# Expert chunks of a two-layer encoder: fold and transposes on 128 rows, the rests by TensorE and ScalarE

**Profile.** How to read it: one execution, slowest core, us unless ns; L and a number is a source line. 1 busy time by engine, 2 the same in 40 slices (tenths; PEclk the granted TensorE clock), 3 DMA queues, 4 the chain that set the end, 5 groups by cost and what they waited for, 6 DMA issues and landing times.

```text
span 1318.9 us, 16197 instructions
## 1 busy us (share of the span) xinstructions
PE 1272.7 (96%) x6018; PEld 975.9 (74%) x6018; DVE 1137.3 (86%) x1038; ACT 967.0 (73%) x998; POOL 66.5 (5%) x49
## 2 busy tenths in 40 slices
PE   9998999999998999999999999999999999999995
PEld 7886888888966776777777777777777777777653
DVE  6676644468788999999999999999999999999997
ACT  5665433346767788888888888888888888888884
POOL 2000510005100010000000000000000000000000
PEclk8998999998999999999999999999999999999998
DMA  9733565554244899999999999999999999999992
GB/s 350 284 127 124 191 216 185 189 189 155 101 160 161 322 360 416 366 389 402 408 419 412 384 394 377 400 411 415 398 387 380 390 405 421 409 393 404 414 404 79
DMA packets 59765, 421.78 MB, mean 320 GB/s; under 512 B 6896, under 2 KB 7056, under 8 KB 9504
## 3 DMA queue, kind: packets, MB, share of 16 engines
q1 hardware_dynamic: 57440, 413.16, 79.8%
q0 software_dynamic: 1856, 7.37, 1.6%
q10 hardware_dynamic: 384, 0.13, 0.1%
HBM read 418.02 MB, written 2.62 MB: 319 GB/s over the span
## 4 chain that ended last, share of the span: by engine, by line
PE 80%; DVE 8%; ACT 6%; DMA 4%; issue 2%; POOL 0%; SPq 0%; POOLq 0%; ACTq 0%; DVEq 0%
PE ps L1646 18%; PE ps L1648 16%; PE ps L1647 16%; PE ps L1883 6%; PE ps L1885 6%; DVE rest L1024 4%; PE ps L1938 3%; ACT head L624 3%; PE ps L1940 3%; DMA stage<-units 2%; PE ps L1892 2%; PE ps L1908 1%; PE ps L1899 1%; DMA rel_bias_by_distance<-rb_rows 1%; DMA bias<-rel_bias_by_distance 1%
## 5 line engine op out<-in xcount | busy, mean ns | idle before, releaser
L1024 DVE TENSOR_TENSOR rest<-stage,head 128x2048 fp32r<-128x2048 f32 x391 | 898.3, 2323 | 27.6 <-ACT head L624 27.4
L624 ACT ACTIVATE head<-stage 128x2048 fp32r<-128x2048 f32 x391 | 740.5, 1912 | 47.0 <-PE ps L1648 30.6
L1646 PE MATMUL ps<-head,hT_head 128*128 128x512 f32 x312 | 127.6, 409 | 0.0
L1648 PE MATMUL ps<-head,hT_rest 128*128 128x512 f32 x312 | 121.9, 391 | 0.0
L1647 PE MATMUL ps<-rest,hT_head 128*128 128x512 f32 x312 | 121.8, 391 | 0.0
L1646 PE MATMUL ps<-head,xT_head 128*128 128x512 f32 x240 | 95.6, 398 | 1.6 <-DVE xT_rest L1211 1.0
L1647 PE MATMUL ps<-rest,xT_head 128*128 128x512 f32 x240 | 94.2, 393 | 0.0
L1648 PE MATMUL ps<-head,xT_rest 128*128 128x512 f32 x240 | 94.2, 392 | 0.0
L692 ACT ACTIVATE hT_head<-ps 128x256 fp32r<-128x256 f32 (+1 forms) x67 | 27.9, 416 | 90.1 <-PE ps L1908 88.8
L1646 PE MATMUL ps<-head,xg_odd 128*128 128x512 f32 x224 | 90.8, 405 | 0.0
L1883 PE MATMUL ps<-head,xg_odd 128*128 128x512 f32 x224 | 90.5, 404 | 0.0
(11 more groups left out here) (287 smaller groups left out, 2030.5 us busy)
## 6 DMA issues: line engine op xcount, KB each, us to landing
stage<-units SPq DMA_DIRECT2D x391, 1024.0 KB, 7.1
ln_rows<-ln_g POOLq DMA_DIRECT2D x4, 512.0 KB, 6.9
ln_rows<-ln_b POOLq DMA_DIRECT2D x4, 512.0 KB, 9.0
rel_bias_by_distance<-rb_rows POOLq DMA_DIRECT2D x1, 1536.0 KB, 12.1
xT_in<-x_channels SPq DMA_DIRECT2D x2, 512.0 KB, 7.1
xa<-x SPq DMA_DIRECT2D x1, 1024.0 KB, 22.1
bias<-rel_bias_by_distance POOLq DMA_DIRECT2D x1, 1024.0 KB, 11.5
out<-xa SPq DMA_DIRECT2D x4, 256.0 KB, 2.0
```

The lines of the kernel that those rows point to most:

```text
L624: act.activation(head_of(k), stage[:, k % STAGE_SLOTS, :], ACT.Copy).then_inc(head_ready, 1)
L1024: dve.tensor_tensor(rest[:, k % STAGE_SLOTS, :], stage[:, k % STAGE_SLOTS, :], head_of(k).bitcast(F32), ALU.subtract).then_inc(rest_ready, 1)
L1646: pe.matmul(dst, lhs_head, rhs_head, start=start, stop=False, skip_group_check=True)
L1648: return pe.matmul(dst, lhs_rest, rhs_head, start=False, stop=stop, skip_group_check=True)
```

**Old kernel.**

- median of 3 runs: 1319.97 us (1319.45 to 1322.99)
- profiled execution: 1320.72 us, its span 1318.9 us
- TensorE busy: 1272.7 us, 96%
- VectorE busy: 1137.3 us, 86%
- ScalarE busy: 967.0 us, 73%
- DMA: 421.78 MB, mean 320 GB/s
- mean granted TensorE clock: 0.986

**Computes.**

```python
def moe_swiglu(x, router_w, w_gate, w_up, w_down):
    xf = x.reshape(b * s, d)                                  # 256 x 1024
    logits = (xf @ router_w).astype(jnp.float32)
    top_vals, top_idx = lax.top_k(logits, TOP_K)              # 2 of 8
    top_w = jax.nn.softmax(top_vals, axis=-1)
    comb = jnp.sum(jax.nn.one_hot(top_idx, N_EXPERTS) * top_w[..., None], axis=1)
    out = jnp.zeros((b * s, d), jnp.float32)
    for e in range(N_EXPERTS):                                # w_gate, w_up 1024 x 3584; w_down 3584 x 1024
        ye = (silu(xf @ w_gate[e]) * (xf @ w_up[e])) @ w_down[e]
        out = out + comb[:, e:e + 1] * ye
    return out
```

**Patch.** The fold's operands now have 128 rows: `lower_half` keeps the lower half in its own partitions 64 to 127, zeros above (written once), and `ident_r` is the identity's right half, 128 x 64. The transposes of light chunks are those of heavy ones, on 128 rows. The rests of the turned product are no longer subtracted by VectorE: after gate and up's first half, TensorE adds (minus identity) x (heads) onto the turned product in PSUM, with 256 columns in a heavy chunk and 128 in a light one, and ScalarE evicts what is left. ScalarE makes one more weight head before that eviction, which stood after it in the order. The dense chunks are as before.

```diff
-        lower_half = order_tile("lower_half", [HALF_CAP, 2 * FC], F32R)
+        lower_half = order_tile("lower_half", [P, 2 * FC], F32R)
-        ident_r = sb("ident_r", [HALF_CAP, HALF_CAP], F32R)
+        ident_r = sb("ident_r", [P, HALF_CAP], F32R)
+        minus_ident = sb("minus_ident", [P, P], F32R)
...
-                act.activation(lower_half[:, :], ps[HALF_CAP:P, 0, :], ACT.Copy).then_inc(lower_taken, 1)
+                act.activation(lower_half[HALF_CAP:P, :], ps[HALF_CAP:P, 0, :], ACT.Copy).then_inc(lower_taken, 1)
...
+            def hT_left_over(again, c):
+
+                g = CHUNK_MOE + again * MOE_CHUNKS + c
+                n = HALF_CAP if light(again, c) else CAP
+                dst = turned_light(g)[:, :, HALF_CAP:CAP] if light(again, c) else turned_rest(g)[:, :, 0:CAP]
+                act.wait_ge(hT_left, again * MOE_CHUNKS + c + 1)
+                act.activation(dst, ps[:, 1, :].rearrange("p (k s) -> p k s", k=2)[:, :, 0:n], ACT.Copy
+                               ).then_inc(hT_ready, 1)
...
                     else:
                         hT_heads(g0 + c, 1, 1)
+                    if c < MOE_CHUNKS - 2:
+                        split(k0 + 3 * c + 6)
+                    hT_left_over(again, c)
...
                     if c < MOE_CHUNKS - 2:
-                        split(k0 + 3 * c + 6)
                         split(k0 + 3 * c + 7)
...
-            act.activation(ident_r[:, :], ident[0:HALF_CAP, 0:HALF_CAP], ACT.Copy).then_inc(ident_rounded, 1)
+            act.activation(ident_r[:, :], ident[:, HALF_CAP:P], ACT.Copy).then_inc(ident_rounded, 1)
+            act.activation(minus_ident[:, :], ident[:, :], ACT.Copy, scale=-1.0).then_inc(ident_rounded, 1)
...
-            def hT_light_rests(g):
-
-                dve.wait_ge(hT_h, g + 1)
-                dve.tensor_tensor(turned_light(g)[:, :, HALF_CAP:CAP],
-                                  ps[:, 1, :].rearrange("p (k s) -> p k s", k=2)[:, :, 0:HALF_CAP],
-                                  turned_light(g)[:, :, 0:HALF_CAP].bitcast(F32), ALU.subtract).then_inc(hT_ready, 1)
...
                     counts()
+                    dve.memset(lower_half[0:HALF_CAP, :].bitcast(F32), 0.0).then_inc(lower_cleared, 1)
                     weights()
...
-                    if light(again, c):
-                        hT_light_rests(g0 + c)
-                    else:
-                        hT_rests(g0 + c, 1, 1)
...
-            def turn_hidden_light(g):
+            def turn_hidden_heavy(g):
 
                 pe.wait_ge(hid_ready, gated_count(g))
                 for f in range(2):
-                    last = pe.transpose(ps[:, 1, f * SEQ:f * SEQ + HALF_CAP], hid[0:HALF_CAP, 0, f * P:(f + 1) * P],
-                                        ident[0:HALF_CAP, 0:HALF_CAP])
+                    last = pe.matmul(ps[:, 1, f * SEQ:f * SEQ + P], hid[:, 0, f * P:(f + 1) * P], ident[:, :],
+                                     is_transpose=True, start=(f == 0), stop=False, skip_group_check=True)
                 last.then_inc(hT_ps, 1)
+
+            def subtract_heads(g, n):
+
+                pe.wait_ge(hT_h, g + 1)
+                pe.matmul(ps[:, 1, :].rearrange("p (k s) -> p k s", k=2)[:, :, 0:n], minus_ident[:, :],
+                          turned_head(g)[:, :, 0:n], start=False, stop=True, skip_group_check=True
+                          ).then_inc(hT_left, 1)
...
-                    if light(again, c):
-                        turn_hidden_light(g0 + c)
-                    else:
-                        turn_hidden(g0 + c, 1, 1)
+                    turn_hidden_heavy(g0 + c)
+                    if last:
+                        subtract_heads(g0 + c, HALF_CAP if light(again, c) else CAP)
...
                                 gate_up(k0 + 3 * c + 2 + half, half, *x_of(c + 1))
+                            if half == 0:
+                                subtract_heads(g0 + c, HALF_CAP if light(again, c) else CAP)
```

More of the change, by code:

```diff
@@ L314, in build @@
         scattered, added, returned = sem("scattered"), sem("added"), sem("returned")
+        lower_cleared = sem("lower_cleared")
+        hT_left = sem("hT_left")
         ident_rounded, lower_taken, folded = sem("ident_rounded"), sem("lower_taken"), sem("folded")
@@ L1889, in fold @@
             def fold(c):
+                pe.wait_ge(lower_cleared, 1)
                 pe.wait_ge(lower_taken, light_count(c))
@@ L2162, in experts @@
                     pe.wait_ge(count_taken, 1)
-                    pe.wait_ge(ident_rounded, 1)
+                    pe.wait_ge(ident_rounded, 2)
                 for c in range(MOE_CHUNKS):
```

**Effect.** New time over old: 1.0092, so slower.

The changed kernel takes 1332.47 us (median of 4 runs, 1331.33 to 1337.81) against 1320.73 us before on the same chip: ratio 1.0092, 95% interval 1.0073 to 1.0112. It is slower by about 12 us, or 0.9%, where 1307 us, faster, was forecast.

What follows compares the result with a forecast made beforehand. TensorE was taken to set the pace at 15.05 us a pair; 0.58 us saved less 0.23 added gave 20 us over 56 pairs, less 5 for ScalarE and 2 for transfers: 1307 us, range 1297 to 1319.

Steps and rivals of the forecast that it cites:

- gave back 5 us for it: ScalarE evicts 0.38 + 0.25 us more a pair, 35 us in all; 5 us of the gain deducted.
- The stream of TensorE: Steady expert pairs: fold and transposes save 0.58 us, subtracting matmuls add 0.23; net 0.35 a pair, 20 us over 56.
- the 0.35 us that were forecast: Expert fold: 64-row fold and successor take 0.38 + 0.43 us against 0.46 for two plain matmuls, 0.35 too much.
- Relief of VectorE: Steady expert stretches: VectorE, 96% busy but not on the chain, loses 0.42 and 0.28 us a pair, no gain itself.
- 2 us were given back: Weight transfers: a 14.7 us pair asks 428 GB/s, at the edge of the 421 slices show; 2 us deducted.
- The strongest way to the other side: Expert pairs: transfers at their limit, late ScalarE stalls TensorE mid-chunk, losing 0.5 us a pair, about 1327 us; slower 0.09.
- the 20 us saved: Expert part: TensorE's net saving of 0.35 us a pair over 56 pairs, before the deductions.

Runs made afterwards that it cites:

- the rows alone: Changed kernel with only the 128-row fold and transposes; rests back on VectorE, no subtracting matmul or eviction, ScalarE's old order: 1304.09 us, ratio 0.9878.

**Why the prediction was wrong.**

**The main cause: an order in ScalarE's queue.** To fill the wait for TensorE's subtraction, the change puts one weight head of 1.9 us directly behind the heads of the turned product, and so ahead of the heads of an expert's output at the expert's end. VectorE, which has the rests of that output in its own queue, stands idle 2.1 us, makes two weight rests of 2.24 us after it, and only then the gated product that TensorE transposes. TensorE waits 1.4 to 2.6 us for it at seven experts' ends, 13.65 us in the trace. With the heads of the expert's output put in front of that weight head the changed kernel took 1315.0 us in place of 1332.5. With the weight head put forward alone, in the kernel before, it took 1335.7 in place of 1321.0. The first edit moves one operation at the seven ends, the second one operation in every chunk, and both leave all work as it is, so this is shown from both sides. The page "PSUM — Partial Sum Buffer" of the Trainium skill, section "Engine vs sequencer instructions", says that the queues of ScalarE and VectorE are strictly first in, first out. The trace agrees: VectorE had a weight rest to make, its head ready since 707.6 us, and did nothing from 708.4 to 710.5.

**The stalls cost more than their length, since the clock falls behind some of them.** At three of the seven ends the granted clock went from 1.00 to 0.50 around the stall, for 3.4 us or, once, about twice that; about 6.8 us of TensorE's time go with it, estimated as one minus the granted clock, added up. The kernel before, the changed kernel with the output's heads first, and the one without the eviction in the old order show no such fall between 440 and 1296 us. Other executions bear this out by their mean granted clock: 0.979 to 0.983 in the changed kernel, 0.984 to 0.986 with the output's heads first. In the ten executions without the eviction, the five slowest (1326 to 1328 us) had 0.977 to 0.982 and the five fastest (1320 to 1323 us) 0.982 to 0.985.

**The step that failed.** The prediction saw that ScalarE is on the chain at the experts' ends and gave back 5 us for it, on the ground of its load: 0.63 us more a pair on an engine 84% busy. It priced how much ScalarE does, and not where in its queue the moved operation stands; that part, 14.7 to 17.5 us, stood in the sum with nothing. The diff showed the moved weight head, and the profile before had no wait of VectorE for the output's heads; which consumer stood behind the moved operation was not asked. It was also taken as harmless that VectorE does not show on the chain: in the trace it doesn't make up its 2 us before the next gated product is due, with 4.48 us of weight rests in front of it.

**The stream of TensorE was forecast right.** The 64-row form was said to cost extra and the 128-row form not. With the rows alone the kernel took 1304.1 us, 17 less than before. The transposes of a light chunk cost 0.22 us as predicted, the two subtractions 0.11 and 0.12. The 64-row fold stretched three intervals of 0.23 us to 1.04 us; the 128-row fold leaves them at 0.69, the 0.35 us that were forecast. The full gain shows only where the fold is not late: with the rows alone TensorE stood idle 7 us more than before in the expert part. The page "TensorEngine Tiling (Array Packing)" of the Trainium skill, section "Key Properties", states that changing the tiling mode drains TensorE. The trace agrees in that TensorE's weight loads had a gap of 0.35 us ahead of the 64-row transposes, which is gone; no run tells a drain from another cost of the 64-row form. The rows are from 900 us of the kernel before and 668 us of the changed one:

```profile
900.60 0.20 PEld L1899 LDWEIGHTS ps<-ident,hid 64*128 64x128 f32 x2 [0.35 <-issue]
```

```profile
668.28 0.37 PEld L1905 LDWEIGHTS ps<-ident,hid 128*128 128x128 f32 x2
```

**Relief of VectorE was called no gain; that was half right.** True for the kernel before, but with the rows alone VectorE came to 17.8% of the chain, so once TensorE is quicker, taking the rests off it is worth something. The subtracting matmuls, 13 us of TensorE's time by their 0.23 us a pair, together with VectorE's relief cost only 3.9 net (1308.0, without the eviction and in the old order, against 1304.1). TensorE's idle time in the expert part fell from 20.1 to 13.2 us between those two.

**The eviction on ScalarE cost about 8 us.** Leaving it out gave 1324.7 us in place of 1332.5; each taken against the kernel before that ran beside it, the difference is 8.9. That is somewhat more than the 5 given back. About 4.4 of these stay when only two columns are evicted. In the traces it shows where TensorE waits to fold, until ScalarE has copied the lower half: 13.7 us in all with the eviction, 9.2 without it.

**The transfers were a smaller matter than feared.** 2 us were given back; halving the bytes brought 4.7 us in the changed kernel and 1.4 in the one before.

**The strongest way to the other side** named 1327 us by saturated transfers and a ScalarE late at the new wait in the middle of gate and up. (Losing 0.5 us in 56 pairs on top of the 20 us saved gives 1328.) The time was near, and that is chance, since the reason was not the one given. The transfers reach 409 GB/s on average with the rows alone, and TensorE waits for heads ahead of the subtraction once in the expert part, for 0.37 us. ScalarE did run late, but at the fold and at the experts' ends.

The parts add up, against 1320.9: rows -16.8, subtraction with VectorE's relief +3.9, order +14.7, eviction +7.7, together +9.5 us; measured +11.7. The order is taken from the kernel before here. In the changed kernel without the eviction it cost 16.7, and with that the sum closes, as it must, since those runs lead from one kernel to the other edit by edit. Each size is good to 2 or 3 us. What is the best place for each of ScalarE's operations was not tried.

**What to carry to other kernels.**

When an operation is moved forward in an in-order queue, look at what stood behind it, and at who waits for that: here 1.9 us ahead of a rare operation cost 15 to 17 us, more than the extra load in every chunk (8 us). A busy share says how much an engine can take, not when it may be late; check the consumers at the rare events (ends of experts) apart from the steady stretch. Padding operands to the full 128 rows with zeros can be cheaper than a smaller matmul, if it stands in a stream of 128-row ones.

**What was not expected of the hardware.**

An eviction of 2 columns from PSUM took ScalarE 0.16 to 0.17 us, against 0.26 to 0.28 for 128 and 0.37 for 256. Halving the bytes of a transfer took the time to landing from 7.4 to 4.4 us, and the rate from 394 to 199 GB/s, with hardly an effect on the run: 4.7 us of 1332. A stall of TensorE of 2.6 us in an otherwise full stream was followed, 0.5 us after its end, by 3.4 us at half the granted clock; it was not so at every stall (none behind the one of 2.57 us that ended at 599.6 us in the same trace).
